# Expert rows stored without their norm, a separate index path for the first two chunks, and a 16-wide expert choice

**Profile.** One profiled execution on the slowest core, in us unless ns is written; L12 is line 12 of the kernel. 1 busy time (PEld: TensorE's weight loads), 2 busy tenths in 40 slices (PEclk: granted clock), 3 DMA queues, 4 the chain that ended last, 5 costly groups with the idle time before them and its releaser, 6 DMA issues.

```text
span 869.0 us, 12926 instructions
## 1 busy us (share of the span) xinstructions
PE 808.6 (93%) x4123; PEld 675.9 (78%) x4123; DVE 575.4 (66%) x705; ACT 487.6 (56%) x615; POOL 221.3 (25%) x181
## 2 busy tenths in 40 slices
PE   3999999999999899999999993499999999999995
PEld 2998888888888678888887882388888888888874
DVE  3456696787776923333333327869899888988895
ACT  5446557547565712222222257078878888888863
POOL 4011353433723411111111003403332233221230
PEclk9999999999999989999999996599999999999998
DMA  5561211231211133333333951479999999999985
GB/s 175 176 194 49 74 51 46 72 97 48 72 48 48 49 97 97 97 97 97 97 97 115 356 207 73 147 266 372 378 379 368 377 382 380 371 368 374 352 172 168
DMA packets 138247, 162.53 MB, mean 187 GB/s; under 512 B 9464, under 2 KB 83296, under 8 KB 138224
## 3 DMA queue, kind: packets, MB, share of 16 engines
q1 hardware_dynamic: 132752, 150.18, 51.3%
q0 software_dynamic: 5472, 12.07, 5.0%
HBM read 154.36 MB, written 15.73 MB: 196 GB/s over the span
## 4 chain that ended last, share of the span: by engine, by line
PE 65%; issue 19%; DVE 9%; POOL 2%; SPq 2%; ACT 1%; DMA 1%; DVEq 0%; POOLq 0%; ACTq 0%
PE pj L1870 20%; PE pj L1619 14%; PE s_ps L1882 10%; PE pj L1607 3%; PE s_ps L1660 2%; PE po_ps L1684 2%; POOL gated_sum L673 2%; DVE lru_w L1283 2%; PE po_ps L1685 2%; PE pj L1858 2%; PE pj L1704 1%; PE pj L1709 1%; DVE e_lo L1468 1%; PE po_ps L1672 1%; PE po_ps L1899 1%
## 5 line engine op out<-in xcount | busy, mean ns | idle before, releaser
L1468 DVE TENSOR_TENSOR e_lo<-e_raw,e_hi 128x2048 fp32r<-128x2048 f32 x96 | 218.2, 2288 | 34.9 <-ACT e_hi L968 34.9
L968 ACT ACTIVATE e_hi<-e_raw 128x2048 fp32r<-128x2048 f32 x96 | 181.8, 1913 | 16.1 <-PE pj L1870 15.7
L1135 DVE TENSOR_TENSOR w_lo<-w_raw,w_hi 128x1024 fp32r<-128x1024 f32 x71 | 95.7, 1358 | 85.2 <-ACT w_hi L771 84.8
L771 ACT ACTIVATE w_hi<-w_raw 128x1024 fp32r<-128x1024 f32 x72 | 74.8, 1052 | 81.3 <-PE pj L1619 69.3
L1870 PE MATMUL pj<-e_hi,chunk_xT_hi 128*128 128x512 f32 x256 | 102.1, 399 | 1.5 <-DVE chunk_xT_lo L1474 1.5
L1619 PE MATMUL pj<-nT_hi,w_hi 128*128 128x512 f32 x256 | 102.0, 398 | 0.5 <-DVE w_lo L1135 0.5
L1619 PE MATMUL pj<-nT_lo,w_hi 128*128 128x512 f32 x256 | 101.4, 396 | 0.0
L1619 PE MATMUL pj<-nT_hi,w_lo 128*128 128x512 f32 x256 | 100.7, 393 | 0.0
L1870 PE MATMUL pj<-e_hi,chunk_xT_lo 128*128 128x512 f32 x256 | 100.6, 393 | 0.0
L1870 PE MATMUL pj<-e_lo,chunk_xT_hi 128*128 128x512 f32 x256 | 100.4, 392 | 0.0
L673 POOL TENSOR_TENSOR gated_sum<-gated 128x512 f32<-128x512 f32 x8 | 17.7, 2207 | 158.9 <-DVE gated L1301 158.9
(11 more groups left out here) (350 smaller groups left out, 1722.8 us busy)
## 6 DMA issues: line engine op xcount, KB each, us to landing
e_raw<-in_moe_w_gate_dram SPq DMA_DIRECT2D x32, 1024.0 KB, 10.1
e_raw<-in_moe_w_up_dram SPq DMA_DIRECT2D x32, 1024.0 KB, 11.0
e_raw<-in_moe_w_down_dram SPq DMA_DIRECT2D x32, 1024.0 KB, 10.8
w_raw<-in_w_in_dram SPq DMA_DIRECT2D x88, 256.0 KB, 3.5
y_rows<-rec SPq DMA_DIRECT2D x8, 512.0 KB, 5.4
w_raw<-in_w_attn_branch_dram SPq DMA_DIRECT2D x16, 256.0 KB, 3.9
w_raw<-in_w_rec_branch_dram SPq DMA_DIRECT2D x16, 256.0 KB, 3.0
w_raw<-in_w_out_dram SPq DMA_DIRECT2D x16, 256.0 KB, 4.8
```

What stands on the lines that cost most here:

```text
L771: nc.scalar.activation(w_hi[s][:, :, :], w_raw[s][:, :, :], ACT.Copy).then_inc(w_hi_ok[s], 1)
L968: nc.scalar.activation(e_hi[k % CONV][:, :], e_raw[k % RAW][:, :], ACT.Copy).then_inc(e_hi_ok, 1)
L1135: V_.tensor_tensor(w_lo[s][:, :, :], w_raw[s][:, :, :], w_hi[s][:, :, :].bitcast(F32), ALU.subtract).then_inc(w_lo_ok[s], 1)
L1468: V_.tensor_tensor(e_lo[k % RAW][:, :], e_raw[k % RAW][:, :], e_hi[k % CONV][:, :].bitcast(F32), ALU.subtract).then_inc(e_lo_ok, 1)
```

**Old kernel.**

| what | value |
|---|---|
| time, median of 3 | 870.12 us (868.51 to 870.53) |
| the profiled execution: its own time | 870.79 us |
| its span | 869.0 us |
| TensorE (PE) busy | 808.6 us, 93% |
| VectorE (DVE) busy | 575.4 us, 66% |
| ScalarE (ACT) busy | 487.6 us, 56% |
| GpSimd (POOL) busy | 221.3 us, 25% |

**Reference program.**

```python
h = h + (g_attn * attn + g_rec * rec) @ w_out
n2 = rms_norm(h, norm_ffn_g)                        # h / sqrt(mean(h*h) + eps) * gain
g_prob = softmax(n2 @ w_group + b_group)            # 4 groups
g_top_p, g_idx = top_k(g_prob, 1)
e_logits = (n2 @ w_router + b_router).reshape(n, 4, 4)
e_top, e_idx = top_k(e_logits[group g_idx], 2)      # 2 experts of that group
weights = softmax(e_top) * g_top_p
for e in range(16):                                 # width 512 inside an expert
    hdn = silu(n2 @ w_gate[e]) * (n2 @ w_up[e])
    out = out + gates[:, e:e + 1] * (hdn @ w_down[e])
h = rms_norm(h + out, final_norm_g)
```

**Modification.**

- The rows that go to DRAM are `resid * gain` without the norm's factor. VectorE makes them in the output stage, one 128-column block after each block of the residual (`gain_rows`), and four DMAs store 256 columns each.
- The factor is applied per slot of a chunk instead: a matmul picks weight and factor of each slot (`cw`, `ws_all`), SiLU takes the factor as its scale, and the product with the second projection multiplies by it once more.
- The rows of the first two chunks are the pairs of experts 0 and 1 with a rank below 128; their indices come from a short path of their own (`first_rows`), before the general one (`pair_slots`, `slot_ids`, whose operations are those of before).
- The choice of two experts works on 16 masked logits for a token instead of 4 gathered ones.
- VectorE's order is new: first indices, slots, two weight splits, the rows' low parts, then weights, the table of chunks and two more splits. The matmul for the slots' scales and the register load of the loop count stand behind the first two expert units on TensorE.

```diff
-        for i in range(TT):
-            if i == TT - 1:
-                sp.wait_ge(xn2_last_ok, 1)
-            else:
-                sp.wait_ge(xn2_ok, i + 1)
-            sp.dma_start(n2_dram[i * P:(i + 1) * P, :], xn2[:, i, :]).then_inc(n2_out, 16)
+        n2_v = n2_dram.rearrange("(i p) d -> p i d", p=P)
+        for it in range(TT):
+            sp.wait_ge(xg_ok, 2 * it + 2)
+            sp.dma_start(n2_v[:, :, 2 * it * P:(2 * it + 2) * P], xn2[:, :, 2 * it * P:(2 * it + 2) * P]
+                         ).then_inc(n2_out, 16)
         sp.wait_ge(lg_mm, KT)
+        sp.wait_ge(ssq_ok, NORM2_SSQ + 2 * TT)
+        sp.sem_inc(flush, 1)
         load_expert_unit(RAW - 2, expert_unit(RAW - 2)[0])
...
-        pool.wait_ge(g2_in, 16)
-        for i in range(TT - 1):
-            pool.wait_ge(xs_ok, i + 1)
-            nc.gpsimd.tensor_tensor(xn2[:, i, :], xn2[:, i, :], g2row[:, :], ALU.mult).then_inc(xn2_ok, 1)
         pool.wait_ge(n2_out, 16 * TT)
-        pool.wait_ge(route_ok, 2)
 
         def gather(p, h):
 
-            after(pool, g_in[h], p * 16)
-            pool.sem_inc(flush, 1)
-            nc.gpsimd.tensor_copy(idx_now[h][:, :], idx[:, bass.ds(p * 2 + h, 1)]).then_inc(idx_ok, 1)
+            if not is_const(p) or p > 0:
+                pool.wait_ge(g_in[h], p * 16)
+                pool.sem_inc(flush, 1)
+                nc.gpsimd.tensor_copy(idx_now[h][:, :], idx[:, bass.ds(p * 2 + h, 1)]).then_inc(idx_ok, 1)
             pool.wait_ge(idx_ok, p * 2 + (h + 1))
             after(pool, xt_full[h], p * 2)
             pool.sem_inc(flush, 1)
@@ -703,6 +707,8 @@
 
         for h in range(2):
             gather(0, h)
+        pool.wait_ge(route_ok, 2)
+        pool.wait_ge(table_ok, 1)
         more = pool.value_load(table[0:1, MAXC + 2:MAXC + 3], min_val=N_E // 2 - 2, max_val=MAXC // 2 - 2)
...
-            nc.scalar.activation(xn2[:, i, c0:c1], X[:, i, c0:c1], ACT.Square, accum_out=stat2[:, col, i:i + 1]
+            n = i if c0 == 0 else TT
+            act.wait_ge(ssq_ok, NORM2_SSQ + n)
+            j0 = 0 if c0 == 0 else i * (c1 - c0)
+            nc.scalar.activation(junk2[:, j0:j0 + c1 - c0], X[:, i, c0:c1], ACT.Square,
+                                 accum_out=stat2[:, col, i:i + 1]
                                  ).then_inc(ssq_ok, 1)
...
-        act.wait_ge(rstd_ok, 2)
-        for i in range(TT - 1):
-            nc.scalar.activation(xn2[:, i, :], X[:, i, :], ACT.Copy, scale=stat2[:, 0, i:i + 1]).then_inc(xs_ok, 1)
         act.wait_ge(lg_ok, 1)
...
+        def slot_scales(c, parity):
+
+            nc.scalar.activation(ws_now[parity][:, :], ws_all[:, bass.ds(c, 1), :].rearrange("p a t -> p (a t)"),
+                                 ACT.Copy).then_inc(w_now_ok, 1)
...
+                slot_scales(c + 1, 1 - h)
                 split_unit_hi(b + 6, p)
                 act.wait_ge(e_used, p * RAW + (b + 4))
                 act.wait_ge(ht_full, m + 2)
-                nc.scalar.activation(hid[:, :], pj[:, 0, :], ACT.Silu).then_inc(silu_ok, 1)
+                act.wait_ge(w_now_ok, c + 2)
+                nc.scalar.activation(hid[:, :], pj[:, 0, :], ACT.Silu, scale=ws_now[1 - h][:, 1:2]
+                                     ).then_inc(silu_ok, 1)
                 split_unit_hi(b + 7, p)
...
+        split_unit_hi(CONV)
+        act.wait_ge(w_slot_full, 1)
+        nc.scalar.activation(ws_all[:, :, :].rearrange("p c t -> p (c t)"), s_ps[:, 0, 0:2 * NIDX], ACT.Copy
+                             ).then_inc(w_slot_ok, 1)
         act.wait_ge(w_slot_ok, 1)
+        slot_scales(0, 0)
+        act.wait_ge(table_ok, 1)
         loops = act.value_load(table[0:1, MAXC + 1:MAXC + 2], min_val=N_E // 2 - 1, max_val=MAXC // 2 - 1)
-        split_unit_hi(CONV)
         act.wait_ge(e_used, 2)
-        nc.scalar.activation(hid[:, :], pj[:, 0, :], ACT.Silu).then_inc(silu_ok, 1)
...
+        def gain_rows(k):
+            c = slice(k * P, (k + 1) * P)
+            dve.wait_ge(g2_in, 16)
+            dve.wait_ge(h_ok, k + 1)
+            V_.tensor_tensor(xn2[:, :, c], X[:, :, c], g2row[:, c].unsqueeze(1).broadcast_to([P, TT, P]), ALU.mult
+                             ).then_inc(xg_ok, 1)
+
...
+            if it < 3:
+                gain_rows(2 * it)
+                gain_rows(2 * it + 1)
...
         n2_lo(KT - 2)
+        gain_rows(KT - 2)
         n2_lo(KT - 1)
+        gain_rows(KT - 1)
...
-        def first_max(vals, top, onehot):
-
-            ch.link(V_.tensor_reduce(top[:, :], vals, AX.X, ALU.max))
-            ch.link(V_.tensor_tensor(t4[:, :, :], vals, b4(top), ALU.is_equal))
-            ch.link(V_.scalar_tensor_tensor(t4[:, :, :], t4[:, :, :], -8.0, ie, ALU.mult, ALU.add))
-            ch.link(V_.tensor_reduce(pick[:, :], t4[:, :, :], AX.X, ALU.min))
-            ch.link(V_.tensor_tensor(onehot[:, :, :], ie8, b4(pick), ALU.is_equal))
+        b4 = lambda t: t.unsqueeze(2).broadcast_to([P, TT, N_G])
...
+        ch.link(V_.tensor_tensor(e16[:, :, :].rearrange("p i (g e) -> p i g e", e=E_G),
+                                 iota_e[:, 1, :].unsqueeze(1).unsqueeze(3).broadcast_to([P, TT, N_G, E_G]),
+                                 pick[:, :].unsqueeze(2).unsqueeze(3).broadcast_to([P, TT, N_G, E_G]),
+                                 ALU.not_equal))
+        ch.link(V_.scalar_tensor_tensor(e16[:, :, :], e16[:, :, :], -3e38, lg[:, :, N_G:], ALU.mult, ALU.add))
         dve.wait_ge(iota_ok, 1)
-        flat = lambda k: masks[:, k].rearrange("p i g e -> p (i g e)")
-        ch.link(V_.tensor_tensor(both[:, 0:TT, :].rearrange("p i e -> p (i e)"), flat(0), flat(1), ALU.add))
+
+        def first_expert(k, top):
+
+            p = pex[:, k * TT:(k + 1) * TT]
+            ch.link(V_.tensor_reduce(top[:, :], e16[:, :, :], AX.X, ALU.max))
+            ch.link(V_.tensor_tensor(t16[:, :, :], e16[:, :, :], b16(top[:, :]), ALU.is_equal))
+            ch.link(V_.scalar_tensor_tensor(t16[:, :, :], t16[:, :, :], -32.0, row16(io_r[:, 0:N_E]),
+                                            ALU.mult, ALU.add))
+            ch.link(V_.tensor_reduce(p, t16[:, :, :], AX.X, ALU.min))
+            ch.link(V_.tensor_tensor(masks[:, k], row16(io_e[:, :]), b16(p), ALU.is_equal))
+
+        first_expert(0, etop1)
+        ch.link(V_.scalar_tensor_tensor(e16[:, :, :], masks[:, 0], -3e38, e16[:, :, :], ALU.mult, ALU.add))
+        first_expert(1, etop2)
+        ch.link(V_.tensor_tensor(both[:, 0:TT, :], masks[:, 0], masks[:, 1], ALU.add))
...
-        dve.wait_ge(g2_in, 16)
-        V_.scalar_tensor_tensor(xn2[:, TT - 1, :], X[:, TT - 1, :], stat2[:, 0, TT - 1:TT], g2row[:, :],
-                                ALU.mult, ALU.mult).then_inc(xn2_last_ok, 1)
         V_.tensor_tensor(ediff[:, :], etop2[:, :], etop1[:, :], ALU.subtract).then_inc(ed_ok, 1)
...
+        def first_rows():
+
+            dve.wait_ge(rank_ok, 1)
+            ch.link(V_.scalar_tensor_tensor(
+                t01[:, :, :], both[:, 0:TT, 0:2].rearrange("p i e -> p e i"), -1000.0,
+                o_ps[:, 0:TT * N_E].rearrange("p (i e) -> p e i", e=N_E)[:, 0:2, :], ALU.mult, ALU.add))
+            for e in range(2):
+                V_.tensor_tensor(roh[:, e * TT:(e + 1) * TT, :], io_m[:, :].unsqueeze(1).broadcast_to([P, TT, CHUNK]),
+                                 t01[:, e, :].unsqueeze(2).broadcast_to([P, TT, CHUNK]), ALU.is_equal
+                                 ).then_inc(oh_ok, 1)
+            for e in range(2):
+                dve.wait_ge(idxp_ok, e + 1)
+                V_.tensor_scalar(idx_now[e][:, :], pj[:, e, 0:1], float(NO_ROW), None, ALU.add).then_inc(idx_ok, 1)
+
...
+        def pair_slots():
+
+            ch.link(V_.tensor_scalar(nch[:, :], cnt, thr[:, 0:1], None, ALU.is_gt))
...
-                V_.tensor_tensor(hid[:, f], hid[:, f], pj[:, 1, f], ALU.mult).then_inc(hid_ok, 1)
+                V_.scalar_tensor_tensor(hid[:, f], pj[:, 1, f], ws_now[h][:, 1:2], hid[:, f], ALU.mult, ALU.mult
+                                        ).then_inc(hid_ok, 1)
...
-        for k in range(CONV):
-            split_unit_lo(k)
+        first_rows()
+        pair_slots()
+        split_unit_lo(0)
+        split_unit_lo(1)
         x_lo_half(0, 0, 0)
         x_lo_half(0, 1, 1)
+        slot_ids()
+        slot_weights()
+        chunk_table()
+        split_unit_lo(2)
+        split_unit_lo(3)
+        dve.wait_ge(table_ok, 1)
         loops = dve.value_load(table[0:1, MAXC + 1:MAXC + 2], min_val=N_E // 2 - 1, max_val=MAXC // 2 - 1)
         split_unit_lo(CONV)
...
-        pe.wait_ge(oh_ok, 1)
+        for e in range(2):
+            pe.wait_ge(oh_ok, e + 1)
+            for i in range(TT):
+                last = mm(pj[:, e, 0:2], roh[:, e * TT + i, :], tokf[:, i, :], start=i == 0, stop=i == TT - 1)
+            last.then_inc(idxp_ok, 1)
+        pe.wait_ge(oh_ok, 3)
         for i in range(2 * TT):
             last = mm(o_ps[0:CHUNK, 128:128 + NIDX], roh[:, i, :], coh[:, i, :], start=i == 0, stop=i == 2 * TT - 1)
...
-        pe.wait_ge(w_sel_ok, 2)
```

(151 more changed lines are left out.)

64 lines of the change are left out of this document (9 added, 55 removed).

**Estimate beforehand.** TensorE waits on VectorE's serial chain before the first expert matmul and is full in the loop behind it. That matmul 12 us earlier, less give-backs, sums to minus 9 us, with 0.3 us for multiplies: 861.3 us, range 857.5 to 865.5.

**Outcome.** New time over old: 0.9943, so faster.

The changed kernel takes 865.21 us (median of 15 runs, 862.99 to 867.95) against 870.12 us before (15 runs, 867.14 to 872.88): a ratio of 0.9943, 95% interval 0.9932 to 0.9955. That is 4.9 us faster; the forecast was 8.8 us, and the measured time lies 0.3 us inside the upper end of the stated range. The profiled execution spans 863.6 us against 869.0. TensorE is busy for 810.2 us, VectorE for 576.9, ScalarE for 487.4 and GpSimd for 198.3, 23 us less than before.

The account below looks back on a forecast made before the run.

Parts of the forecast that it names:

- GpSimd's multiplies slow small VectorE operations: Routing chain: choice operations of 2.31 and 2.29 us contend with GpSimd's gain multiplies (6.99 us); removing that work gives minus 6.1 us.
- The first expert matmul 12 us earlier: Ahead of the expert loop: earlier masks, gather beside the slot computation, two splits instead of four; matmul at about 551, before 563.14.
- 3 us given back ahead of the loop: After the first expert matmul: slot matmuls about 2 us, exposed register load 0.5, late first splits 0.5.
- the slot matmuls: On TensorE, now standing after the first two expert units: about 2 us given back.
- the wait for the register load: After the slot matmuls, ahead of the loop: the load is exposed, 0.5 us given back.
- The first two units: First expert matmuls on TensorE: 7.63 us for two units as before, half clock at first.
- the loop's first splits are a little late: Start of the expert loop: its first splits come a little late, 0.5 us given back.
- The loop left as it was: Expert loop: TensorE is full there, so what the chain ahead gives up should reach the end.
- The likeliest case: Whole kernel: minus 9 us, 0.3 us counted for column-block multiplies, 861.3 us; faster by over 0.3% at 0.94.
- the way to a slower kernel: Hidden product: each of 16 chunks scales twice; 0.75 us more per chunk makes 12 us, time 873; slower: 0.03.
- The multiplies by column block: Output stage: eight of about 0.6 us fall into VectorE's idle time; 0.3 us counted for them.

**Why the prediction was right and too large.**

The direction held, and so did the range, by 0.3 us at its upper end; the gain was forecast as 8.8 us and is 4.9. (The forecast's terms, 12 us less 3 and 0.3, add up to 8.7.) Read from one shared point in the output stage to the end, the traces show 5.5 us. The 3.3 us between 8.8 and 5.5 are 2.6 in the expert loop, 1.0 ahead of it and 0.1 behind it, less 0.3 that was set aside for multiplies that cost nothing.

- **GpSimd's multiplies slow small VectorE operations: right, and the main cause of the gain.** With nothing but these three multiplies left out, the kernel before took 863.4 us against 870.2 in the same series of runs, 5.5 us less from the shared point on. The three operations of 2.31, 2.29 and 2.08 us fell to 0.17 to 0.18, while ScalarE's copies beside them stayed. The Trainium skill, "SBUF — State Buffer", section "Who interferes with whom", says that a VectorE instruction with two inputs in SBUF contends with a GpSimd instruction that reads SBUF, and that the ports which the two engines share are an exclusive lock. By that rule, the trace agrees: each slow operation lasts about as long as one multiply (6.99 us for three), and the reduction with one input between them took 0.17 us.
- **The first expert matmul 12 us earlier: right.** It comes 12.1 us earlier, at 551.06 us as forecast. Half of it is the point above. The other half is the index path of the first two chunks: with that path alone taken out of the changed kernel, the first expert matmul came 6.1 us later, and the kernel took 870.3 us, no less than before. The path also takes the first gathers out of the time of VectorE's weight splits, beside which GpSimd's copy of an index column took 2.09 us instead of 0.19. It works together with the fewer splits ahead of that matmul, two (4.40 us) instead of four (8.81); neither was run without the other in the kernel before.
- **3 us given back ahead of the loop: 1.0 too little.** From the first expert matmul to the first transposes of a hidden product the changed kernel takes 20.7 us, and before it was 16.7. Two terms were near: the slot matmuls took 1.74 us (2 forecast), and the wait for the register load 0.6 (0.5). Two were mis-sized. The first two units, counted as 7.63 us as before, took 8.02: they began at a granted clock of 0.50 (1.2 GHz), and it rose to 1.00 (2.4 GHz) 4.8 us after the first matmul instead of 4.1. This term moved between 7.2 and 8.5 us from trace to trace with that moment, and what set the moment stays open. The other is "the loop's first splits are a little late (0.5 us)": ScalarE's table load for SiLU, 1.28 us, stands between the scales and the first SiLU, and behind it the next copies and splits, so that TensorE waited 0.99 us for the first hidden product. With the load moved ahead of the wait for the scales, that wait was gone. The Trainium skill, "ScalarE: Activation LUTs", section "What ACT_TABLE_LOAD costs", gives about 1.28 us for the load, and this trace agrees. It adds a drain of about 1.38 us for each switch; here the trace differs, as the load ended at 563.18 and SiLU started at 563.20.
- **The loop left as it was: wrong, and the largest miss.** The likeliest case held no term for the second scale in the hidden product; it stood only as the way to a slower kernel, at 0.75 us a chunk. That mechanism is real, and smaller: the whole loop grew by 0.18 us a chunk, 252.64 us for 14 chunks against 250.07, and 0.12 of it came back without the scale. The product with a scale takes 0.476 us a half against 0.414. Before, the transposes came at nearly the moment when the product was ready (7 short waits in a stretch of 240 us); in the changed kernel 28 loads wait for it there. With the plain product, its factor moved into the slot's output weight, 1.69 of the 2.57 us came back. SiLU's own scale (0.690 us against 0.598) costs nothing in the loop: without it 14 chunks took 251.02 us against 250.95. Of the remaining 0.9 us, 0.7 stand in slower matmuls of the down projection (78.2 us against 77.5 in 14 chunks), for a reason that stays open.
- **The multiplies by column block, 0.3 us: they cost nothing.** The eight of 0.68 us fit into VectorE's idle time: the output stage takes 42.04 us from its first addition to the shared point before and after, and the routing's first operation on the logits starts 4.23 us behind that point in both.

The main cause of the measured 4.9 us: GpSimd's multiplies left VectorE's path (5.5 us at the end of the trace). In the order in which the steps were run, the own index path gave 5.3 us more, and the rest of the change took 5.3 us back, half of it ahead of the loop and half inside it, the greater part of the latter through the second scale in the hidden product.

**What to carry to other kernels.**

- A tiny operation that takes ten times its usual time is worth more than its line in the list of busy times says: look at what the other engines do in just that stretch. Three GpSimd operations left out gave as much as the whole rewrite, 5.5 us.
- A factor that is taken out of one place is paid in another. Put it where it is applied once for a row and where no matmul waits for the result, not into a product that an engine without idle time needs in every round. Here an operation 0.06 us longer, twice a chunk, cost 1.7 us.
- When an engine is busy throughout, look at how late its inputs arrive. Inputs that come just in time leave no room for a longer operation, though the page shows no idle time.

**What the runs showed of the hardware.**

- A VectorE multiply-multiply with a per-row factor and one input in PSUM takes 0.476 us for 128x256 float32, the plain product 0.414. SiLU on 128x512 with a scale from a tile takes 0.690 us, without one 0.601.
- GpSimd's copy of one index column (128x1) took 0.19 us, and 2.09 us beside a VectorE split of two SBUF inputs. Three VectorE operations on 128x16 with two SBUF inputs took 2.08 to 2.31 us beside GpSimd multiplies of 2.3 us each, and 0.17 to 0.18 without them.
- The same 24 matmuls took 7.18 to 8.51 us in seven traces, at a mean granted clock of 0.79 to 0.65: they all began at 0.50, and the clock rose 3 to 6 us into them. A stage behind an idle stretch of TensorE is to be compared with the granted clock beside it.
- One and the same program ahead of the output stage took up to 2.8 us less or more from one profiled execution to another (the shared point lies at 522.05 to 524.89 us in the five traces of changed kernels), while the output stage itself took the same 42.04 us each time. Differences of 1 us between kernels can be read only from a point that they share, not from the span.
